# Every product in plain float32 with weights stationary for column outputs, in a hybrid decoder layer on 8 cores

## The edit

All products become plain float32 matmuls on the weights as loaded, and the splits are gone. Where the output is wanted in columns (tokens along the free axis), the 128 x 128 weight tiles are stationary and the 66 or 64 token columns move: queries, output projection, gate and up. The output gates, the values and the down product keep the tokens stationary and move 512 or 256 weight columns. The four slots of x in rows are no longer loaded; TensorE turns x on chip. The narrow key and value weights come in two full slots in place of four half ones. The residual and the second norm are kept in columns, and all four slots of x are loaded ahead of the first weight slot. The diff, cut to its core:

```diff
-W_GK, W_SM, W_SQ, W_GQ, W_GG, W_XT, W_GV, W_WO, W_FFN = 0, 4, 8, 16, 20, 28, 32, 40, 56
+W_GK, W_SM, W_SQ, W_GQ, W_GG, W_GV, W_WO, W_FFN = 0, 4, 6, 14, 18, 26, 34, 50
+WO_PARTS = (2, 3, 0, 1)
...
-LOADS = []
-for _j in range(4):
-    LOADS += [("x", _j), ("w", _j)]
+LOADS = [("x", _j) for _j in range(4)] + [("w", _j) for _j in range(4)]
...
+            if kind == "x":
+                sp.dma_start(to[:, :], xw[n]).then_inc(raw_loaded[RING[d]], 16)
+            elif n == NSLOT - 1:
+                for i in range(2):
+                    half = slice(QC * NW // 2 * i, QC * NW // 2 * (i + 1))
+                    sp.dma_start(to[:, half], ws[n][:, half]).then_inc(last_part[i], 16)
+            else:
+                sp.dma_start(to[:, :], ws[n]).then_inc(raw_loaded[RING[d]], 16)
+            if d == 7:
+                sp.dma_start(wa[:, 0:KT, :].rearrange("p k r -> p (k r)"), wa_in).then_inc(wa_loaded, 16)
                 sp.dma_start(cst[:, :], cst_in).then_inc(cst_loaded, 16)
                 sp.dma_start(posb[:, :], pos).then_inc(pos_loaded, 16)
...
+            wait_load(pool, ("x", j))
+            chunk = raw[RING[LOAD_OF["x", j]]][:, :].rearrange("p (c t) -> p c t", c=QC)
+            pool.tensor_copy(hT[:, QC * j:QC * j + QC, :], chunk[:, :, H0:WT]).then_inc(x_own, 1)
+            pool.wait_ge(u_ready, QC * (j + 1))
+            pool.tensor_copy(uf[:, QC * j:QC * j + QC, :], u[:, QC * j:QC * j + QC, H0:WT]).then_inc(uf_ready, 1)
...
-            act.activation(piece(whi, p), piece(raw, p), ACT.Copy).then_inc(hi_done, 1)
...
+        def turned_out(kt):
+            act.wait_ge(u_turned, kt + 1)
+            act.activation(u[:, kt, :], ps[1 + kt % 3][:, :], ACT.Copy).then_inc(ut_ready, 1)
...
-            dve.tensor_tensor(piece(low, p), piece(raw, p), piece(whi, p).bitcast(F32), ALU.subtract).then_inc(lo_done, 1)
...
+                dve.tensor_scalar(u[:, kt, :], raw[RING[LOAD_OF["x", j]]][:, WT * c:WT * c + WT], par[:, R_ATTN + kt:R_ATTN + kt + 1], None,
+                                  ALU.mult).then_inc(u_ready, 1)
...
-        def three(dst, a, b, first, last):
-
-            pe.matmul(dst, a[0], b[0], start=first, stop=False, skip_group_check=True)
-            pe.matmul(dst, a[1], b[0], start=False, stop=False, skip_group_check=True)
-            return pe.matmul(dst, a[0], b[1], start=False, stop=last, skip_group_check=True)
-
-        def weight(w, c, a=0, n=NW):
-            return tiles(whi, w, c, 1)[:, 0, a:a + n], tiles(low, w, c, 1)[:, 0, a:a + n]
-
...
+        def mm(dst, stationary, moving, first, last):
+            return pe.matmul(dst, stationary, moving, start=first, stop=last, skip_group_check=True)
...
+        def slot_columns(w, c, bank, moving, n, first, last):
+
+            for f in range(4):
+                ins = mm(ps[bank][:, n * f:n * f + n], weight(w, c, P * f, P), moving, first and f == 0, last)
+            return ins
+
+        def gk(j):
             for c in range(QC):
...
+                kt = QC * j + c
+                pe.wait_ge(u_ready, kt + 1)
+                for h in range(GH):
+                    ins = mm(ps[h][:, :], weight(j, c, DK * h, DK), u[:, kt, :], kt == 0, kt == KT - 1)
...
+        def small(s):
+
+            for c in range(8):
+                kt = 8 * s + c
+                first, last = kt == 0, kt == KT - 1
+                if first:
+                    pe.wait_ge(wa_loaded, 16)
+                w = raw[RING[LOAD_OF["w", W_SM + s]]][:, SMALL * c:SMALL * c + SMALL]
+                mm(ps[5][0:(APAD + 1) * RANK, :], wa[:, kt:kt + APAD + 1, :].rearrange("p k r -> p (k r)"), u[:, kt, :], first, last)
+                mm(ps[4][:, 0:KEYS], w[:, 0:P], u[:, kt, K0:WT], first, last)
+                ins = mm(ps[4][:, KEYS:2 * KEYS], w[:, P:2 * P], u[:, kt, K0:WT], False, last)
...
+        def turn_u(kt):
+            pe.wait_ge(uf_ready, 4)
+            pe.wait_ge(gk_free, GH)
+            if kt >= 3:
+                pe.wait_ge(ut_ready, kt - 2)
+            for t in range(TT):
+                ins = pe.transpose(ps[1 + kt % 3][:, P * t:P * t + P], u[:, kt, P * t:P * t + P], ident)
+            ins.then_inc(u_turned, 1)
...
+        def attended(kt):
+            pe.wait_ge(a_ready, TT)
+            if kt >= 3:
+                pe.wait_ge(xa_act if kt % 2 == 0 else xa_dve, (kt - 3) // 2 + 1)
+            for t in range(TT):
+                ins = mm(ps[1 + kt % 3][:, 0:GH * Q], u[:, kt, P * t:P * t + P], a[:, t, :], t == 0, t == TT - 1)
+            ins.then_inc(xt_done, 1)
...
+        def queries(w):
...
+            for c in range(QC):
+                kt = QC * m + c
+                ins = slot_columns(w, c, bank, uf[:, kt, :], Q, kt == 0, kt == KT - 1)
...
+        def output_gate(w):
...
+            for c in range(QC):
+                kt = QC * m + c
+                ins = mm(ps[5 - g][0:Q, :], uf[:, kt, :], weight(w, c, 0, NW), kt == 0, kt == KT - 1)
...
+        def values(w):
...
+            for c in range(QC):
+                kt = QC * m + c
+                for n in range(2):
+                    h = 2 * g + n
+                    ins = mm(gla_out(h), xa[:, kt, h, :], weight(w, c, DV * n, DV), kt == 0 and n == 0, kt == KT - 1)
...
+        def project_out(w):
...
+            for c in range(QC):
+                ins = slot_columns(w, c, WO_BANK[n], mixT[:, QC * m + c, :], Q, i == 0 and c == 0, i == 3 and c == QC - 1)
+            ins.then_inc(w_used, 1)
...
+        def residual_stats():
+            pe.wait_ge(h_sq, 4)
+            for kt in range(KT):
+                ins = mm(ps[6][0:Q, 0:1], hsq[:, kt, :], ones[:, 0:1], kt == 0, kt == KT - 1)
+            ins.then_inc(stat2_done, 1)
             pe.wait_ge(diag2_ready, 1)
...
-                        ins = pe.matmul(ps[0][0:Q, :], uf[:, kt, :], unsplit(w, c), start=first, stop=last, skip_group_check=True)
...
-                        for n, part in enumerate(weight(w, c)):
-                            ins = pe.matmul(ps[1][:, :], ub[:, kt, :], part, start=first and n == 0, stop=last and n == 1, skip_group_check=True)
...
-        def turn_up(b):
-
-            pe.wait_ge(up_rows, b + 1)
-            if b:
-                pe.wait_ge(hid_ready, b)
-            else:
-                pe.wait_ge(rb2_ready, 1)
-            for f in range(4):
-                ins = pe.matmul(ps[3][:, OWN * f:OWN * f + OWN], usb[:, P * f:P * f + P], pair_sum, start=True, stop=True)
-            ins.then_inc(up_turned, 1)
-
...
+        def gate(w, b, j):
+            wait_load(pe, ("w", w))
+            if j == 0 and b >= 2:
+                pe.wait_ge(gate_out, b - 1)
+            for c in range(QC):
+                kt = QC * j + c
+                if b == 0 and c == 0:
+                    pe.wait_ge(u2_ready, j + 1)
+                ins = slot_columns(w, c, gate_bank(b), uf[:, kt, :], Q, kt == 0, kt == KT - 1)
+            ins.then_inc(w_used, 1)
+
+        def up(w, b, j):
+            wait_load(pe, ("w", w))
+            if j == 0 and b >= 2:
+                pe.wait_ge(hid_ready, b - 1)
+            for c in range(QC):
+                kt = QC * j + c
+                ins = slot_columns(w, c, up_bank(b), uf[:, kt, HALO:Q], OWN, kt == 0, kt == KT - 1)
+            ins.then_inc(w_used, 1)
+
+        def down(w, b, n):
+            bank = ps[Y_BANK[n]]
+            if w < NSLOT - 1:
+                wait_load(pe, ("w", w))
+            if n == 0:
+                pe.wait_ge(hid_ready, b + 1)
+            if b == 0:
+
+                for f in range(4):
+                    mm(bank[0:Q, P * f:P * f + P], hT[:, 4 * n + f, :], ident, f == 0, False)
+            for c in range(QC):
+                if w == NSLOT - 1 and c % 2 == 0:
+                    pe.wait_ge(last_part[c // 2], 16)
+                ins = mm(bank[0:Q, :], hid[:, b % 2, c, :], weight(w, c, 0, NW), False, b == FB - 1 and c == QC - 1)
+            ins.then_inc(w_used, 1)
```

More of the change, by code:

```diff
@@ L167 @@
[L167 to L174, removed]
+LOADS = [("x", _j) for _j in range(4)] + [("w", _j) for _j in range(4)]
+LOADS += [("w", _w) for _w in range(4, NSLOT)]
+FGAIN_AT = W_FFN + 8
+OWNED = 9
+HOLDS = {f"own{_r}": (0, NSLOT) for _r in range(OWNED)}
+HOLDS["mix"] = 0, W_SQ + 2
@@ L175 @@
+HOLDS["k"] = W_GV, NSLOT
+for _r in range(4):
+    HOLDS[f"u{_r}"] = W_GV + 4 + _r, NSLOT
+for _r in range(2):
+    HOLDS[f"t{_r}"] = W_WO + 6 + _r, NSLOT
+HOLDS["prob"] = W_WO + 6, NSLOT
 RING, _filled = [], {}
@@ L225, in build @@
     SLOT = 4 * QC * NW
[L226 to L241, removed]
@@ new lines, in build @@
+    xa, o_t = place("attended", [P, KT, GH, Q])
+    t1, _ = place("t1", [P, GH, WT], at=o_t)
+    t2, _ = place("t2", [P, GH, WT], at=o_t + SLOT)
+    for r in range(2):
+        raw[f"t{r}"], _ = place(f"raw_t{r}", [P, QC * NW], at=o_t + SLOT * r)
+    prob, o_p = place("prob", [Q, 2, RH, KEYS])
+    sqb, _ = place("x_squares", [P, QC * WT], at=o_p)
+    raw["prob"], _ = place("raw_prob", [P, QC * NW], at=o_p)
+    mix, o_m = place("mix", [Q, DM])
```

(309 more changed lines are left out.)

1388 lines of the change are left out of this document (308 added, 1080 removed).

## The program it belongs to

```python
u = rms_norm(h, attn_norm)
gq, gk, gv, gg, ga, sq, sk, sv = split_cols(u @ w_in)      # 512, 512, 1024, 1024, 16, 1024, 128, 128 columns
o_gla = gla_group(gq, gk, gv, gg, ga, w_a_up, b_a_up, gla_norm)   # gated linear attention, 4 heads, chunks of 64
o_swa = swa_sink_group(sq, sk, sv, sinks, positions)       # window 128, 16 heads on 2 key heads, rotary, sinks
h = h + concat([o_gla, o_swa]) @ w_out
v = rms_norm(h, ffn_norm)
g = causal_conv3(v @ w_gate) + conv_b                      # 5632 columns
h = h + (silu(g) * (v @ w_up)) @ w_down
y = rms_norm(h, final_norm)
```

## Where the time went without the edit

| | before |
|---|---|
| time, median of 3 runs | 650.83 us (649.69 to 683.75) |
| profiled execution, span of its slowest core | 648.6 us (cores 640.9 to 648.6) |
| PE busy | 594.9 us (92%), 2566 matmuls |
| DVE busy | 430.2 us (66%) |
| ACT busy | 369.1 us (57%) |
| POOL busy | 69.2 us (11%) |
| HBM read | 201.00 MB, 311 GB/s over the span |
| chain that ended last | PE 58%, DMA 22%, DVE 8%, ACT 5%, issue 4% |

### Its profile

How to read it: one execution, slowest core, us unless ns; L and a number is a source line. 1 busy time by engine, 2 the same in 40 slices (tenths; PEclk the granted TensorE clock), 3 DMA queues, 4 the chain that set the end, 5 groups by cost and what they waited for, 6 DMA issues and landing times.

```text
span 648.6 us, 6783 instructions; the slowest of 8 cores (640.9 to 648.6 us)
## 1 busy us (share of the span) xinstructions
PE 594.9 (92%) x2566; PEld 376.8 (58%) x2566; DVE 430.2 (66%) x496; ACT 369.1 (57%) x425; POOL 69.2 (11%) x51
## 2 busy tenths in 40 slices
PE   8899999999998999999999989898988888978883
PEld 6788744469996664546464736464644536354462
DVE  3996659878779696566566565663737548273784
ACT  5653375677788675365565555553617446272674
POOL 0771000000003001101000010101010101001012
PEclk9999999989999999999998989998998998989898
DMA  7965699899999999999999999999999999999961
GB/s 240 340 230 184 214 321 347 287 294 332 331 303 330 326 305 320 341 342 339 348 339 334 342 345 342 345 327 340 345 345 344 337 331 346 344 347 338 336 221 35
DMA packets 29504, 201.97 MB, mean 311 GB/s; under 512 B 3326, under 2 KB 3710, under 8 KB 5790
## 3 DMA queue, kind: packets, MB, share of 16 engines
q1 hardware_dynamic: 29216, 200.21, 91.6%
q0 software_dynamic: 176, 1.07, 0.7%
q10 hardware_dynamic: 80, 0.26, 0.2%
HBM read 201.00 MB, written 0.52 MB: 311 GB/s over the span
## 4 chain that ended last, share of the span: by engine, by line
PE 58%; DMA 22%; DVE 8%; ACT 5%; issue 4%; POOL 1%; SPq 1%; POOLq 0%; ACTq 0%; DVEq 0%
DMA raw_own<-ws 17%; PE ps L1495 16%; PE ps L1385 8%; PE ps L1386 8%; PE ps L1387 8%; PE ps L1513 6%; DMA raw_turned<-ws 5%; PE ps L1505 4%; PE ps L1395 3%; DVE low_own L975 2%; ACT whi_extra L691 1%; DVE conv L1261 1%; ACT whi L691 1%; PE ps L1432 1%; ACT conv L855 1%
## 5 line engine op out<-in xcount | busy, mean ns | idle before, releaser
L975 DVE TENSOR_TENSOR low_own<-raw_own,whi 128x1024 fp32r<-128x1024 f32 (+2 forms) x76 | 117.4, 1558 | 82.8 <-ACT whi L691 82.4
L691 ACT ACTIVATE whi<-raw_own 128x1024 fp32r<-128x1024 f32 (+2 forms) x76 | 98.0, 1301 | 72.3 <-DMA raw_own<-ws 31.8
L1495 PE MATMUL ps<-raw_own,query_rows 128*66 128x512 f32 x160 | 73.2, 604 | 0.0
L643 POOL TENSOR_TENSOR silu<-silu,rstd_bcast 128x256 f32<-128x256 f32 x11 | 22.7, 2061 | 342.2 <-ACT silu L862 342.2
L1495 PEld LDWEIGHTS ps<-raw_own,query_rows 128*66 128x66 f32 x160 | 22.4, 143 | 41.2 <-issue 40.2
L1513 PE MATMUL ps<-whi,hiddenT 128*128 128x512 f32 x88 | 40.1, 455 | 5.6 <-DVE hiddenT L1278 5.6
L1385 PE MATMUL ps<-uT_hi,whi 128*128 128x512 f32 (+1 forms) x96 | 34.2, 357 | 3.8 <-DVE low_own L975 3.8
L1505 PE MATMUL ps<-whi,ub 128*128 128x512 f32 x88 | 36.4, 414 | 0.1
L1387 PE MATMUL ps<-uT_lo,whi 128*128 128x512 f32 (+1 forms) x96 | 33.9, 353 | 0.0
L1513 PE MATMUL ps<-low_own,hiddenT 128*128 128x512 f32 x80 | 33.0, 412 | 0.0
L1505 PE MATMUL ps<-whi_last,ub 128*128 128x512 f32 x44 | 19.9, 453 | 14.2 <-DVE low_late L975 3.6
(11 more groups left out here) (376 smaller groups left out, 1502.2 us busy)
## 6 DMA issues: line engine op xcount, KB each, us to landing
raw_own<-ws SPq DMA_DIRECT2D x86, 1024.0 KB, 20.1
raw_late<-ws SPq DMA_DIRECT2D x18, 1024.0 KB, 29.1
raw_decay<-ws SPq DMA_DIRECT2D x10, 1024.0 KB, 23.0
raw_sums<-ws SPq DMA_DIRECT2D x10, 1024.0 KB, 27.2
raw_scored<-ws SPq DMA_DIRECT2D x10, 1024.0 KB, 27.3
raw_keys<-ws SPq DMA_DIRECT2D x9, 1024.0 KB, 26.7
raw_gated<-ws SPq DMA_DIRECT2D x9, 1024.0 KB, 27.4
raw_mixed<-ws SPq DMA_DIRECT2D x8, 1024.0 KB, 31.8
```

The costliest lines, as they stand in the source:

```text
L643: pool.tensor_tensor(sg[:, :, :], sg[:, :, :], rB2[:, 0:OWN].rearrange("p (o t) -> p o t", o=1) .broadcast_to([P, 4, OWN]), ALU.mult).then ...
L691: act.activation(piece(whi, p), piece(raw, p), ACT.Copy).then_inc(hi_done, 1)
L975: dve.tensor_tensor(piece(low, p), piece(raw, p), piece(whi, p).bitcast(F32), ALU.subtract).then_inc(lo_done, 1)
L1495: ins = pe.matmul(ps[0][0:Q, :], uf[:, kt, :], unsplit(w, c), start=first, stop=last, skip_group_check=True)
```

## On the chip

Change in run time: +31.6%.

| | before | changed |
|---|---|---|
| time | 649.69 and 650.83 us | 855.69 and 855.71 us |
| ratio, changed to before | | 1.316 (95% interval 1.311 to 1.321) |
| span of the slowest core | 648.6 us | 853.8 us (cores 852.0 to 853.8) |
| PE busy | 594.9 us (92%) | 827.9 us (97%) |
| DVE, ACT busy | 430.2, 369.1 us | 110.0, 73.2 us |

The kernel is slower by 31.6%. The prediction was slower with 818 us and a range up to 848 us: the direction is right, the size is 38 us short and outside the range.

A forecast was written before the change was run, and what follows sets the result against it. TensorE was taken to bound the changed kernel without a gap: start near 19 us, attention stages 323, second norm 15, feed-forward 461, tail 15, total 815 us at full clock; predicted 818 us, range 790 to 848 us.

The forecast's parts named there:

- Bound by the weight stream and TensorE together before, by TensorE alone after: Feed-forward: TensorE and DMA share the limit before; after, TensorE alone needs 461 us against the stream's 405 us.
- Stationary weights at 0.111 us per record: Column products with 128 x 128 weights stationary: records 0.111 us apart, so a slot of 32 records takes 3.55 us.
- The up slots: Feed-forward: 44 up slots at 3.4 us each, against 3.55 us for each gate slot.
- The strongest way to the other side: Stationary loads hide under matmuls, column slots cost 1.8 us, kernel about 650 us; chance of within 2%: 0.03.
- VectorE's and ScalarE's relief buys nothing: Splits, up transposes and four x slots leave VectorE and ScalarE, but their work runs beside the stream; the path is TensorE.
- The sum at full clock: Whole kernel: start 19 us, attention stages 323, second norm 15, feed-forward 461, tail 15; total 815 us.
- The tail: End of the kernel, after the feed-forward: 15 us.
- The second norm: Between output projection and feed-forward, on the path with a 3.6 us GpSimd power: 15 us with small stalls.
- The granted clock: Total taken at full clock; short stretches at half clock may add to 815 us, giving 818 us.
- The slots of x ahead of the weights: Kernel start: first weights come behind 4 MB of x, so the first product starts near 19 us, not 7.85 us.

## Review

### Why the prediction had the direction right and the size wrong

**Main cause of the 31.6%.** The changed kernel is bound by TensorE from its first product to its last, because plain float32 products take more of TensorE's time than the float32r parts that they replace, and the time of the weight stream, which used to set the pace of the feed-forward, no longer hides it. In the trace before, a float32r pass of 512 columns starts every 0.23 us, so a two-pass product costs 0.46 us and a three-pass one 0.69 us; a plain one costs 0.86 us. With this done alone to the up and down products of the kernel before, tokens stationary and order unchanged, the kernel took 737.4 us against 659.9 us on the same chip, and its feed-forward 471 us against 384 us. The changed kernel's feed-forward takes 469 us where its clock is held at full. The Trainium skill, "FP8 and Floating Point Precision", TensorE Precision Notes, says that true float32 takes four passes through the array; this case's traces come near it, with 0.86 us against 0.23 us, a factor of 3.7.

Of the 205 us between the two spans, some 85 us are these passes in the feed-forward, 41 us are half clock in the feed-forward and 10 us half clock in the attention, 13 us are the later first product, 2 us come back in the tail, and the remaining 58 us lie in the attention stages. There a slot of four three-pass products cost 2.8 us before (4 x 0.69), and a slot costs 3.4 to 3.6 us now; no run took these stages apart.

**Bound by the weight stream and TensorE together before, by TensorE alone after: right.** The forecast put the feed-forward at 3.07 us per slot of the stream before, and at 3.4 to 3.55 us per slot of TensorE after. The DMA engines fell from 341 to 299 GB/s, TensorE waited 18 us in all.

**Stationary weights at 0.111 us per record: right.** The price was read from 16 records of a small score product. A slot of 32 records took 3.52 to 3.58 us (predicted 3.55), a down slot 3.43 us (predicted 3.45). The up slots were put at 3.4 us for their 64 columns in place of 66, and took 3.57 us as the gate slots did: 44 of them are the 8 us by which the feed-forward at full clock was put too low. The strongest way to the other side, that weight loads hide under the matmuls and a column slot costs 1.8 us, did not come. Its price of 650 us was also wrong by the forecast's own terms: with the feed-forward held at the 405 us of the stream, and 28 query and output-projection slots cheaper by 1.75 us each, the sum comes to about 710 us.

**VectorE's and ScalarE's relief buys nothing: right by the stage times.** They lost 320 and 296 us of busy time, and no stage ahead of the tail became shorter (the tail by 2 us). With plain up and down products alone, which also take most of their work in the feed-forward away, the kernel before became slower too. No run relieved them with TensorE's work left as it was.

**The sum at full clock: near as a whole, with terms that missed both ways.** Forecast: 338 us to the feed-forward, measured 335.9 us, of which about 10 us are half clock. Forecast: feed-forward 461 us, measured 469 us with the clock held. The tail was put at 15 us and took 8 us. The second norm was put at 15 us with a power of 3.6 us on GpSimd; that row was of another shape, the power took 0.55 us here and 0.57 us in the second norm before, and from the last projection product to the first gate product the trace shows 5.5 us. Without its half clock the changed kernel would have taken about 804 us (an estimate: 855.7 less 51), against the forecast's 815 (its terms add up to 814): the sum was 11 us too high, which by luck hid a part of the next miss.

**The granted clock: the step that failed.** The forecast was a sum of 815 us at full clock, to which "short stretches at half clock may add", and it added 3 us. The stretches were neither short nor cheap: the clock was at 1.2 GHz from 334 to 422 us, and again from 119 to 139 us. By the starts of the products this cost 41 us (12 column slots at 6.83 us in place of 3.57 us, and 2 us in the products behind them until the clock rose) and 10 us, 51 us in place of 3. With eight wide matmuls that bridge the second norm the kernel took 819.0 us in place of 855.7 us, the clock at 1.00 throughout the stretch: inside the predicted range. The forecast put a price on the time that TensorE spends in the norm, and none on what the norm does to the clock of the products behind it. These are 12 slots, gate, up and gate again, all narrow column products, and they went on for 82 us at half clock; the clock rose 3 us after the first wide down product behind them had begun. With four wide matmuls put behind the first gate slot the clock was back 4 us into them and the kernel took 823.5 us. The Trainium skill, "TensorE: Matmul & The Clock Gate", section on the clock gate, has the half clock as the state of an idle array, which sustained matmul activity ends. These traces agree with it in part only. The fall in the norm came close to waits (2.7 us in the 5.5 us, none longer than 1.2 us), but the fall at 119 us came with no wait in TensorE's records; and at half clock PE was counted busy 76 of 76 us in 66-column products while the granted clock stayed at 0.50.

**The slots of x ahead of the weights: right.** The start was put at 19 us and came at 21.2 us. With x and weights in turn it came at 12.8 us and cores 0 to 3 ended some 9 us earlier, on another chip.

Open: whether the first wait of the norm (1.0 us) or its 32 one-column records brought the clock down; the bridge filled both. The second wait, for the scale, is not needed for it: on core 3 of the changed kernel the clock was already at 0.50 from 332.3 us, while the one-column records ran from 330.9 to 333.6 us and that wait was still ahead. The extra time of the attention stages (68 us from the first key product to the feed-forward, about 10 of them half clock) is read from the two traces, and no run took it apart. The bridge was timed on another chip than the changed kernel, so its gain of 37 us rests on two chips; the clock in its windows does not.

### What to carry to other kernels

Before trading split low-precision passes for one plain float32 product, price both by the distance of starts in a trace: removing work from VectorE and ScalarE is worth nothing if it lengthens the engine that then sets the time. When a change turns long runs of wide matmuls into narrow ones, look at what precedes each run: here a pause with a string of tiny products in front of it left the whole run at half clock, and eight wide matmuls that bridged it cost about 4 us and gave back about 40. A busy share of 100% says nothing of this; read the granted clock beside it. And when a price is taken from another place of the trace, take the row with the same shape: the power that stood for 3.6 us had two columns, and the one-column power took 0.6 us in both kernels.

### What the runs showed of the hardware

- In the changed kernel the granted clock stayed at 0.50 through 82 us of column products (335.9 to 417.8 us), float32 with 66 or 64 moving columns and a weight load each, at a PE busy share of 1.00 from 343 us on. With the second norm bridged by eight wide matmuls it stayed at 1.00 through the same products (343 to 419 us).
- A column slot took 3.57 us with 64 moving columns and with 66.
- The clock also fell at 118.7 us, where TensorE had no wait by the records: just before it stood four records of a product with 16 partitions (115.67 to 117.6 us). It rose at 139 us, behind turns of x with 128 columns and the start of a column slot. The other runs built on this kernel show it too, with 0.63 to 0.70 as the mean clock of 28 us (112 to 140 us, or 104 to 132 us with x and weights loaded in turn). No run took this fall apart. A row of the timeline of PE, then windows, of the changed kernel:

```profile
115.67 1.98 PE L839 MATMUL ps<-a_lowT,w_a_up_sb 16*128 16x512 f32 x4
```

```profile
119.00:126.00 7.00, 7.00 (x26) 5.68 (x26) 0.16 (x1) 0.24 (x1) 0.00 (x0) 0.50 0.32 98
...
134.00:139.00 5.00, 5.00 (x26) 5.00 (x26) 4.33 (x3) 2.99 (x5) 0.00 (x0) 0.50 0.59 193
140.00:200.00 60.00, 60.00 (x424) 49.27 (x424) 20.50 (x57) 13.34 (x29) 0.00 (x0) 1.00 0.62 203
```

- A power of 66 x 2 values on GpSimd took 3.6 us in the kernel before (the mean of 1.6 and 5.6 us) and 0.70 us in the changed one; one of 66 x 1 values took 0.57 us and 0.55 us.
- The kernel before took 650 us on one chip and 660 us on another. On the second its two slowest cores had a mean granted clock of 0.894 to 0.903, the other six 0.915 to 0.945 and 643 to 650 us, near the 641 to 649 us of the first chip.
